# A two-layer hybrid decoder: order of the first projections, and the form of the last norm

**Profiler page.** How to read it: one execution, slowest core, us unless ns; L and a number is a source line. 1 busy time by engine, 2 the same in 40 slices (tenths; PEclk the granted TensorE clock), 3 DMA queues, 4 the chain that set the end, 5 groups by cost and what they waited for, 6 DMA issues and landing times.

```text
span 1362.4 us, 17708 instructions
## 1 busy us (share of the span) xinstructions
PE 1327.6 (97%) x6198; PEld 646.1 (47%) x6198; DVE 616.5 (45%) x1347; ACT 288.6 (21%) x552; POOL 0.2 (0%) x4
## 2 busy tenths in 40 slices
PE   8999989999999999999999999899999999999995
PEld 7646453434444443444476465434444443444442
DVE  2455662443434344344454566433434344343435
ACT  2333221111111111111242342111111111111111
POOL 0000000000000000000000000000000000000000
PEclk9999999999999999999999999999999999999998
DMA  6733629999999999999756327399999999999993
GB/s 230 301 124 124 273 106 357 412 413 413 415 412 413 413 415 413 413 413 414 305 198 251 116 72 314 129 403 414 413 413 413 414 415 413 413 414 415 413 413 144
DMA packets 95005, 455.36 MB, mean 334 GB/s; under 512 B 6128, under 2 KB 6512, under 8 KB 75376
## 3 DMA queue, kind: packets, MB, share of 16 engines
q1 hardware_dynamic: 94960, 454.76, 83.4%
HBM read 453.69 MB, written 1.05 MB: 334 GB/s over the span
## 4 chain that ended last, share of the span: by engine, by line
PE 89%; DVE 4%; DMA 4%; ACT 1%; SPq 1%; issue 1%; DVEq 0%
PE ps L930 31%; PE ps L873 9%; PE ps L965 8%; PE psA L965 8%; PE psA L889 7%; PE ps L757 6%; PE ps L753 4%; PE psA L798 4%; DMA wbuf<-in_exp_w_up 3%; PE psA L819 2%; PE ps L889 2%; PE psA L945 2%; PE ps L717 2%; DMA stage<-in_w_in 1%; PE psA L898 1%
## 5 line engine op out<-in xcount | busy, mean ns | idle before, releaser
L930 PE MATMUL ps<-wbuf,XT 128*64 128x512 f32 x1024 | 230.7, 592 | 0.9 <-DMA wbuf<-in_exp_w_up 0.8
L930 PE MATMUL ps<-wbuf,misc 128*64 128x512 f32 x1024 | 230.7, 592 | 0.0
L1707 DVE SCALAR_TENSOR_TENSOR misc<-misc,ps 128x256 f32<-128x256 f32 x64 | 30.8, 481 | 378.8 <-ACT misc L1205 378.8
L930 PEld LDWEIGHTS ps<-wbuf,XT 128*64 128x64 f32 x1024 | 73.4, 137 | 147.6 <-issue 144.4
L930 PEld LDWEIGHTS ps<-wbuf,misc 128*64 128x64 f32 x1024 | 73.4, 137 | 146.5 <-issue 146.5
L873 PE MATMUL ps<-SelR,X 128*128 128x512 f32 x512 | 129.7, 405 | 1.5 <-DVE misc L1671 0.9
L1251 DVE TENSOR_TENSOR ACC<-ACC,psA 128x512 f32<-128x512 f32 x192 | 125.7, 682 | 1.6 <-DVE X L1284 0.2
L965 PE MATMUL ps<-wbuf,misc 128*64 128x512 f32 x512 | 124.0, 605 | 0.0
L965 PE MATMUL psA<-wbuf,misc 128*64 128x512 f32 x512 | 120.7, 592 | 0.0
L889 PE MATMUL psA<-Y,SelT 128*128 128x512 f32 x384 | 116.5, 412 | 0.0
L757 PE MATMUL ps<-stage,XT 128*128 128x512 f32 x256 | 114.3, 601 | 0.0
(11 more groups left out here) (279 smaller groups left out, 1144.5 us busy)
## 6 DMA issues: line engine op xcount, KB each, us to landing
wbuf<-in_exp_w_gate SPq DMA_DIRECT2D x128, 1024.0 KB, 15.2
wbuf<-in_exp_w_up SPq DMA_DIRECT2D x128, 1024.0 KB, 18.1
wbuf<-in_exp_w_down SPq DMA_DIRECT2D x64, 2048.0 KB, 16.6
stage<-in_w_in SPq DMA_DIRECT2D x12, 2048.0 KB, 7.7
stage<-in_w_out SPq DMA_DIRECT2D x8, 1024.0 KB, 6.7
rowp<-in_rows SPq DMA_DIRECT2D x4, 1024.0 KB, 6.8
stage<-in_w_in SPq DMA_DIRECT2D x2, 1024.0 KB, 4.8
wbuf<-in_sh_w_gate SPq DMA_DIRECT2D x2, 1024.0 KB, 4.9
```

What stands on the lines that cost most here:

```text
L930: mm = pe.matmul(ps[0][64 * e:64 * e + CAP, :], XG[k][:, CAP * (2 * p + e):CAP * (2 * p + e + 1)], wgu[b][:, e, :, k, :], start=(k == 0), ...
L1707: dve.scalar_tensor_tensor(Hh, HS, gslot, ps[0][:, F:2 * F], ALU.mult, ALU.mult)\
```

**Timings so far.**

| | before |
|---|---|
| median of 3 runs | 1363.38 us |
| the profiled execution's own time | 1364.28 us |
| its span | 1362.4 us |
| TensorE (PE) busy | 1327.6 us, 97% |
| VectorE (DVE) busy | 616.5 us, 45% |
| ScalarE (ACT) busy | 288.6 us, 21% |
| DMA | 455.36 MB, 334 GB/s over the span |
| chain that ended last | PE 89%, DVE 4%, DMA 4% |

**Task.**

```python
def layer_norm(x, g, b):
    mu = xf.mean(-1, keepdims=True)
    var = jnp.mean(jnp.square(xf - mu), -1, keepdims=True)
    y = (xf - mu) * lax.rsqrt(var + LN_EPS) * g + b

def reference(x, ...):
    for l in range(DEPTH):                       # DEPTH = 2
        y = token_mixer(x, w_in[l], ...)         # begins with h = einsum('bsd,de->bse', x, w_in)
        x = layer_norm(ALPHA * x + y, ln1_g[l], ln1_b[l])
        y = moe(x, ...)                          # 64 experts of 1024 x 256, three matrices each
        x = layer_norm(ALPHA * x + y, ln2_g[l], ln2_b[l])
    return x
```

**Modification.** In the first layer (`l == 0`) both tiles are transposed and copied before any unit; then come the small group's two tiles, then the second group's. The filler matmuls between the two (8 of them) are left out. The second layer keeps its order. In the last norm the addition also gives the sum of its half row (`tensor_tensor_reduce` into `sums`), the mean comes from two short operations, ScalarE squares the centred row with a running sum and takes the root, and VectorE writes the output in halves, each stored by a transfer of its own. The new small tiles `sums`, `means`, `squares` and `eps_col` lie in `lnb`; `mean_ready`, `squares_ready` and `half_ready` are new semaphores.

```diff
@@ -485,9 +492,11 @@
                         load_in(l + 1, gi)
                     sp.reg_add(before_dp, before_dp, 2 * octets)
             for t in range(NT):
-                sp.wait_ge(x2_ready, NT * (layers - 1) + t + 1)
-                sp.dma_start(out[t * P:(t + 1) * P], Xv[:, t, :]).then_inc(out_stored, 16)
-            sp.wait_ge(out_stored, 16 * NT)
+                for n in range(2):
+                    cs = slice(n * 512, (n + 1) * 512)
+                    sp.wait_ge(half_ready, 2 * t + n + 1)
+                    sp.dma_start(out[t * P:(t + 1) * P, cs], Xv[:, t, cs]).then_inc(out_stored, 16)
+            sp.wait_ge(out_stored, 16 * 2 * NT)
 
 
         @block.gpsimd
@@ -724,15 +733,19 @@
                 first_columns(0)
                 if l:
                     keep_busy(ident16, some_ones, 4)
+                    pe.wait_ge(xt_read, 2)
+                    unit_of_tile(0, 0)
+                    unit_of_tile(1, 0, ms=(0,))
+                    first_columns(1)
+                    unit_of_tile(1, 0, ms=(1,))
+                    pe.wait_ge(xt_read, 4)
+                    unit_of_tile(0, 1).then_inc(proj_done, 1)
                 else:
-                    keep_busy(filler[:, 0:P], filler[:, P:5 * P], 8)
-                pe.wait_ge(xt_read, 2)
-                unit_of_tile(0, 0)
-                unit_of_tile(1, 0, ms=(0,))
-                first_columns(1)
-                unit_of_tile(1, 0, ms=(1,))
-                pe.wait_ge(xt_read, 4)
-                unit_of_tile(0, 1).then_inc(proj_done, 1)
+                    first_columns(1)
+                    pe.wait_ge(xt_read, 4)
+                    unit_of_tile(0, 0)
+                    unit_of_tile(0, 1).then_inc(proj_done, 1)
+                    unit_of_tile(1, 0)
                 unit_of_tile(1, 1).then_inc(proj_done, 1)
                 u = 2
                 count = [0, 0]
@@ -1232,8 +1245,12 @@
                 act.activation(spare, ones[:, 0:1], ACT.Sqrt)
                 if l + 1 == layers:
                     for t in range(NT):
-                        act.wait_ge(S.rms_in, 6 + t)
-                        act.activation(rstd[:, t:t + 1], rstd[:, t:t + 1], ACT.Sqrt).then_inc(S.rms_out, 1)
+                        act.wait_ge(mean_ready, t + 1)
+                        link(act.activation(XT[:, D * t:D * (t + 1)], ACCv[:, t, :], ACT.Square,
+                                            bias=means[:, t:t + 1], accum_out=squares[:, t:t + 1]))
+                        link(act.activation(rstd[:, t:t + 1], squares[:, t:t + 1], ACT.Sqrt, scale=1.0 / D,
+                                            bias=eps_col))
+                        act.sem_inc(S.rms_out, 1)
                 act.reg_add(before_dp, before_dp, 2 * octets)
 
 
@@ -1735,26 +1752,49 @@
                 dve.wait_ge(S.norm2_loaded, 16)
                 if l + 1 < layers:
                     dve.wait_ge(ln_cols_loaded, 16 * (l + 1))
-                for t in range(NT):
-                    for n in range(2):
-                        q = 2 * n + t
-                        dve.wait_ge(S.sc_done, 16 * octets + q + 1)
-                        a = ACCv[:, t, n * 512:(n + 1) * 512]
-                        add(a, a, ps[SCATTER_BANK[q]]).then_inc(S.acc_done, 1)
-                        dve.wait_ge(S.acc_done, 16 * octets + ACC0 - 3 + 2 * t + n)
-                        if t == 1 and n == 1 and l + 1 < layers:
-                            columns_out(l + 1, 0)
-                        half_stats(t, n, ACCv)
-                    if l + 1 == layers:
-                        layer_norm(t, ACCv, 6 + t)
-                        dve.sem_inc(x2_ready, 1)
-                    else:
+                if l + 1 < layers:
+                    for t in range(NT):
+                        for n in range(2):
+                            q = 2 * n + t
+                            dve.wait_ge(S.sc_done, 16 * octets + q + 1)
+                            a = ACCv[:, t, n * 512:(n + 1) * 512]
+                            add(a, a, ps[SCATTER_BANK[q]]).then_inc(S.acc_done, 1)
+                            dve.wait_ge(S.acc_done, 16 * octets + ACC0 - 3 + 2 * t + n)
+                            if t == 1 and n == 1:
+                                columns_out(l + 1, 0)
+                            half_stats(t, n, ACCv)
                         variance(t)
                         dve.wait_ge(S.rms_out, 6 + t)
                         link(dve.reciprocal(rstd[:, t:t + 1], rstd[:, t:t + 1]))
                         link(dve.scalar_tensor_tensor(shift[:, t:t + 1], bag[:, t, 0:1], -1.0, rstd[:, t:t + 1],
                                                       ALU.mult, ALU.mult))
                         dve.sem_inc(scale_set, 1)
+                else:
+                    link(dve.memset(eps_col, EPS))
+                    for t in range(NT):
+                        for n in range(2):
+                            q = 2 * n + t
+                            dve.wait_ge(S.sc_done, 16 * octets + q + 1)
+                            link(dve.memset(sums[:, t, n:n + 1], 0.0))
+                            a = ACCv[:, t, n * 512:(n + 1) * 512]
+                            link(dve.tensor_tensor_reduce(a, ps[SCATTER_BANK[q]], a, 1.0, 0.0, ALU.add, ALU.add,
+                                                          sums[:, t, n:n + 1]))
+                            if n == 0:
+
+                                dve.sem_inc(S.acc_done, 1)
+                        link(tt(means[:, t:t + 1], sums[:, t, 0:1], sums[:, t, 1:2], ALU.add))
+                        link(dve.tensor_scalar(means[:, t:t + 1], means[:, t:t + 1], -1.0 / D, None, ALU.mult))
+                        dve.sem_inc(mean_ready, 1)
+                    for t in range(NT):
+                        link(dve.scalar_tensor_tensor(Xv[:, t, :], ACCv[:, t, :], means[:, t:t + 1], rowp[:, 0:D],
+                                                      ALU.add, ALU.mult))
+                        dve.wait_ge(S.rms_out, 6 + t)
+                        link(dve.reciprocal(rstd[:, t:t + 1], rstd[:, t:t + 1]))
+                        for n in range(2):
+                            cs = slice(n * 512, (n + 1) * 512)
+                            dve.scalar_tensor_tensor(Xv[:, t, cs], Xv[:, t, cs], rstd[:, t:t + 1],
+                                                     rowp[:, D + n * 512:D + (n + 1) * 512],
+                                                     ALU.mult, ALU.add).then_inc(half_ready, 1)
 
 
 # ---- launch: one core; inputs and outputs as the reference has them ----
```

More of the change, by code:

```diff
@@ L257, in hybrid_kernel @@
         spare = view(lnb, 30, 1)
+        sums = view(lnb, 31, NT, 2)
+        means = view(lnb, 35, NT)
+        squares = view(lnb, 37, NT)
+        eps_col = view(lnb, 39, 1)
         def C(name):
@@ L295, in hybrid_kernel @@
         filler_set = sem("filler_set")
+        mean_ready = sem("mean_ready")
+        squares_ready = sem("squares_ready")
+        half_ready = sem("half_ready")
         ln_cols_loaded = sem("ln_cols_loaded")
```

**Outcome.** The edit hardly moved the run time (-0.48%).

| | before | after |
|---|---|---|
| median | 1363.62 us (6 runs, 1362.63 to 1366.69) | 1356.66 us (6 runs, 1355.59 to 1357.81) |
| ratio | | 0.9952, 95% interval 0.994 to 0.9965 |
| the profiled execution's own time, its span | 1364.28 us, 1362.4 us | 1357.46 us, 1355.6 us |
| end of the first two groups' projection | 25.15 us | 20.80 us |
| VectorE, from the last additions to its end | 12.80 us | 10.76 us |

The kernel became faster by 6.96 us by the medians, half a percent; the interval of the ratio says 4.8 to 8.2 us.

What follows compares the result with a forecast made beforehand. Bound at the start by the second group's weights, then TensorE; at the end by VectorE. Savings of 4.2 us (start), 2.5 us (VectorE) and 0.2 us (last store) made 6.9 us: 1356.5 us, range 1354.5 to 1360.0 us.

Steps and rivals of the forecast that it cites:

- The start: First layer, first two groups' projection on TensorE: ends at 20.9 us instead of 25.15 us, saving 4.2 us.
- A fall of the clock at the new wait for the copies: First layer: all 96 passes at the low rate, 10 us more; with only 2.7 us regained, about 1366.5 us; slower 0.03.
- Keeping the gain through the experts: After the start, TensorE's next loads hang on its own progress, so the 4.2 us gain stays through the expert stage.
- The last norm on VectorE: Kernel's end, where VectorE alone sets the time: it ends near 1356.8 us instead of 1359.29 us, 2.5 us earlier.
- the statistics: Last norm: four statistics of 0.69 us leave VectorE, 2.8 us with their links.
- the memsets: Last norm on VectorE: four short memsets are added and cost about 0.4 us.
- The addition with a sum: Last norm on VectorE: additions with sums were taken at the price of the plain ones.
- The mean's two short operations: Last norm on VectorE: two short operations for each tile replace the aggregates; no separate size given.
- ScalarE's squares: Last norm: about 1.2 us a tile, hidden behind the pass of 1.28 us and the other tile's work.
- The last store: End of the kernel: the last store, half as large, may give 0.2 us.

**Why the prediction was right.**

**The main cause** of the faster time is the first layer's order. TensorE had waited for the second group's weights, which it had at 13.44 us with the old order and at 13.39 us with the new one, and had kept work for behind this landing that did not need them. With the order changed alone the kernel took 1359.25 us against 1363.14 us, ratio 0.9973 (0.9963 to 0.9983), and the first two groups' projection ended at 20.80 instead of 25.15 us. That is 3.7 us by the ratio. The other part, the last norm's new form alone, gave a ratio of 0.9983 (0.9974 to 0.9993), 2.3 us.

**The start: predicted 4.2 us, measured 4.35 us.** I had put the end of the first two groups at 20.9 us: TensorE's own chain, without an idle moment, to the end of the small group at 13.6 us, just behind the landing, and then 64 passes at full clock. The end came at 20.80 us, but the profiled execution got there by another way. Its small group ended at 12.41 us, as the first transposes took 1.05 us where the kernel before has 1.46 us and began 0.4 us earlier; TensorE then waited 0.99 us, and the landing set the end. The two bounds, 13.6 and 13.4 us, lie so close that this hardly changed the number, which is luck. In two other profiled executions with the new order the chain was as forecast, 96 passes with no wait among them: from 9.81 to 20.79 us with the order changed alone, and from 10.15 to 21.15 us in the changed kernel with whole stores. So the same start gave 4.0 to 4.4 us, by when the opening transposes were done.

A fall of the clock at the new wait for the copies, the way to a slower time that I named, did not occur: that wait was 0.80 us and the clock stayed at 1.00. I had priced it at 10 us, with all 96 passes at the low rate. Each fall that these traces show, the one behind the old idle stretch included, cost about 1.7 us, so that price was far too high.

The kernel of before, run with ten filler matmuls in the idle stretch, shows what the 4.35 us are: sixteen passes fell from 3.35 to 1.95 us and eight transposes from 1.42 to 1.05 us, about 1.7 us for the clock, at a granted clock of 1.00 where it had been 0.59. The other 2.6 us, worked out as the rest, are work moved ahead of the landing; the sixteen passes and the transposes take 2.67 us at full clock.

**Keeping the gain through the experts: right for the mean, too simple for one execution.** I had said that what follows hangs on TensorE's own progress and that the gain stays through the experts. From 21 to 85 us TensorE is busy without a gap before and after, as said. At 94 us the profiled execution after was 4.36 us ahead, at the first layer's routing 2.7 us, at the second layer's 3.7 us, at the last expert pair 4.2 us. The stages' lengths in six profiled executions, split at the memset of the gates in each layer, at a memset at the second layer's start, and at the last expert pair's activation, are, in us ("wait filled" is the kernel before with fillers in the idle stretch, "whole stores" the changed kernel with one store for each tile):

| kernel | to routing 1 | experts 1 | mixers 2 | experts 2 | low clock seen near |
|---|---|---|---|---|---|
| before | 187.6 | 507.4 | 163.6 | 480.6 | 770 |
| after | 184.9 | 508.1 | 161.9 | 480.1 | 116 |
| order alone | 183.2 | 507.5 | 161.9 | 480.4 | none of the two |
| norm alone | 189.3 | 508.0 | 161.9 | 480.6 | 121 |
| before, wait filled | 188.1 | 508.5 | 163.6 | 480.0 | 119 and 770 |
| whole stores | 183.5 | 508.1 | 161.9 | 480.2 | none of the two |

The expert stages keep their length within 1.1 and 0.6 us. With the order changed alone they took 507.5 and 480.4 us against 507.4 and 480.6 us before, though they began over 4 us earlier, so the weight stream takes nothing back. The 0.6 to 0.7 us more in the first expert stage of the kernel after are there with the norm alone as well, which has the old start; their cause is open. The mixer stages come in two lengths, 1.7 us apart: 183.2 against 184.9 us with the new order, 187.6 against 189.3 us with the old one, and 161.9 against 163.6 us in the second layer. (Whole stores took 183.5 us; wait filled took 188.1 us, which is 189.3 us less the 1.2 us that its fillers save.) Each long one has a stretch at the low clock. In the kernel after it is this, in windows:

```profile
114.00:115.00 1.00, 1.00 (x10) 1.00 (x10) 0.00 (x0) 0.74 (x2) 0.00 (x0) 0.89 0.07 16
115.00:118.00 3.00, 3.00 (x7) 1.45 (x7) 2.15 (x10) 0.00 (x0) 0.00 (x0) 0.50 0.00 0
118.00:119.00 1.00, 1.00 (x4) 0.52 (x3) 0.60 (x2) 0.00 (x0) 0.00 (x0) 0.90 0.00 0
```

and with the order changed alone, at the same place in the program and the same times:

```profile
115.00:118.00 3.00, 3.00 (x10) 1.46 (x9) 2.20 (x11) 0.00 (x0) 0.00 (x0) 1.00 0.00 0
```

The profiled executions of before and after have one such fall each, in different layers, so they cancel in the spans. That the six runs of after lie in two clusters, 1355.59 to 1355.91 us and 1357.41 to 1357.81 us, fits one fall more or less, but it is not shown: only one of the six has a trace, the mean granted clocks on record (0.994 to 0.996 in either cluster) do not tell them apart, and the nine runs with the order alone spread evenly from 1358.0 to 1360.84 us.

**The last norm on VectorE: predicted 2.5 us, measured 2.04 us.** This is the step that was mis-sized. I took the statistics at 2.8 us and charged 0.4 us for the memsets, which is 2.4 us net; the forecast of 2.5 us had 0.1 us more than its terms. The additions with their statistics and waits took 5.88 us before; the additions with sums, with the memsets, took 3.90 us, so 1.98 us net. With the statistics at my 2.8 us, what stands around the new additions came to 0.82 us where I had 0.4 us. The addition with a sum itself runs in the 0.69 us of a plain one, as assumed, but a read of the accumulator (0.08 us) and waits of up to 0.26 us between it, the memset and the next addition stand around it. The mean's two short operations took the place of the aggregate's two at the same length (1.09 us for both tiles), as predicted. The passes over the tiles, to which I had given no change, went from 5.83 to 5.77 us, although writing in halves costs 0.24 us of it. ScalarE's squares were hidden, as predicted: 1.15 us each, where I had said about 1.2 us.

**The last store: predicted 0.2 us, measured 0.58 us.** With the stores put back to whole tiles the stretch behind VectorE was 3.13 us instead of 2.53 us, and VectorE's part 0.24 us shorter, so the halves are worth 0.36 us net. My 0.2 us had no row behind it. The median time from issue to landing was 2.6 us for 512 KB and 2.1 us for 256 KB. For transfers that GpSimd issues, the Trainium skill, "DMA: Bandwidth & Descriptors", section "Anatomy of one DMA — SWDGE (gpsimd) path", gives about 2.0 us and the bytes at 436 GB/s, an estimate of 3.2 and 2.6 us for the two. The difference between the sizes, 0.6 us, is near the 0.5 us of the trace; both totals are above the trace's 2.6 and 2.1 us by 0.5 to 0.6 us, where SyncE issues the store.

The two misses at the end, 0.46 us too much and 0.38 us too little, nearly cancel: 2.7 us predicted, 2.62 us measured, and in all 6.9 us predicted against 6.96 us by the medians. The closeness of the total is partly luck, and so is that of the start.

**What to carry to other kernels.**

Where an engine waits for a transfer that lands at a fixed time, list what it does right behind the landing and ask which of that needs only data that is already there. Moving it ahead shortens the path by its length, and what the fall of the clock behind the idle stretch cost comes back as well (here 2.6 and 1.7 us). At the end of a kernel, a last store cut in two shortens the end by the difference in landing times, here 0.60 us, as long as the cut costs the writing engine less (0.24 us). Before two single executions are compared, cut them into stages: 1.7 us here came and went with the granted clock at a place that the change did not touch.

**What the runs showed of the hardware.**

I had not expected the granted clock to fall where the trace shows TensorE busy all the time. In the first layer it happened in three of six profiled executions, in or just behind a run of 24 matmul passes of 65 columns (112.3 to 115.3 us in the kernel after), and lasted a little over 3 us at 0.50 of full speed (the whole of 115 to 118 us there, and a part of the window on either side), which is the lower of the two levels, 1.2 GHz; it cost 1.7 us. The Trainium skill, "TensorE: Matmul & The Clock Gate", section "What's actually happening", says that the gate has just two states, half rate and full rate; the windows that lie wholly in the fall, at 0.50, agree. In the second layer it happened in two of six, behind short waits of 0.70 and 1.10 us for VectorE (at 765 to 768 us in the kernel before), at the same cost. The same 24 passes stand in the other three executions, and the same waits, within 0.02 us, in the other four, without a fall. Why it falls in one execution and not in another of the same code is open.

An addition of 128x512 from PSUM that also sums its row takes VectorE 0.69 us, as much as the plain one; its price is the 0.08 us accumulator read and the waits around it.
